# Recurrent gates as split products, with their weights in the weight stream

**Profile.** How to read it: one execution, slowest core, us unless ns; L and a number is a source line. 1 busy time by engine, 2 the same in 40 slices (tenths; PEclk the granted TensorE clock), 3 DMA queues, 4 the chain that set the end, 5 groups by cost and what they waited for, 6 DMA issues and landing times.

```text
span 1977.9 us, 25190 instructions
## 1 busy us (share of the span) xinstructions
PE 1915.3 (97%) x9036; PEld 1489.8 (75%) x9036; DVE 1065.6 (54%) x1709; ACT 787.7 (40%) x1249; POOL 143.7 (7%) x229
## 2 busy tenths in 40 slices
PE   7999999999999999999999999999999999999997
PEld 6767888888887777688888888655566877777776
DVE  6676644334455666644443356655656555655553
ACT  5466432212234444432312234555544344444431
POOL 2100000000000000000000000000002054531000
PEclk9999999999999999999999999999999999999998
DMA  6322222323322111222322232111212232322221
GB/s 235 116 89 99 93 96 95 117 76 97 102 98 75 65 55 62 76 96 95 112 90 86 98 111 78 43 43 52 88 64 77 91 91 76 87 75 76 85 82 70
DMA packets 48588, 173.81 MB, mean 88 GB/s; under 512 B 7360, under 2 KB 9536, under 8 KB 48384
## 3 DMA queue, kind: packets, MB, share of 16 engines
q1 hardware_dynamic: 41472, 160.53, 23.8%
q0 software_dynamic: 7040, 12.29, 2.4%
HBM read 168.58 MB, written 4.21 MB: 87 GB/s over the span
## 4 chain that ended last, share of the span: by engine, by line
PE 86%; DVE 7%; ACT 4%; issue 3%; DMA 1%; DVEq 0%; ACTq 0%; SPq 0%
PE ps L412 16%; PE ps L414 15%; PE ps L413 15%; PE sc L412 5%; PE sc L414 5%; PE sc L413 5%; PE tr L414 4%; PE tr L412 4%; PE tr L413 4%; PE sc L515 3%; PE ps L560 3%; PE tr L526 2%; DVE Wl L1243 1%; ACT Wh L854 1%; DMA Wr<-in_w 1%
## 5 line engine op out<-in xcount | busy, mean ns | idle before, releaser
L854 ACT ACTIVATE Wh<-Wr 128x1024 fp32r<-128x1024 f32 (+2 forms) x276 | 308.8, 1119 | 677.2 <-PE ps L414 314.3
L412 PE MATMUL ps<-Hh,Wh 128*128 128x512 f32 x1144 | 473.6, 414 | 0.3 <-DVE Wl L1243 0.2
L1243 DVE TENSOR_TENSOR Wl<-Wr,Wh 128x1024 fp32r<-128x1024 f32 (+2 forms) x276 | 361.9, 1311 | 199.2 <-ACT Wh L854 198.3
L414 PE MATMUL ps<-Hh,Wl 128*128 128x512 f32 x1144 | 447.8, 391 | 0.0
L413 PE MATMUL ps<-Hl,Wh 128*128 128x512 f32 x1144 | 446.4, 390 | 0.0
L412 PEld LDWEIGHTS ps<-Hh,Wh 128*128 128x128 f32 x1144 | 214.9, 188 | 77.8 <-issue 32.4
L414 PEld LDWEIGHTS ps<-Hh,Wl 128*128 128x128 f32 x1144 | 214.7, 188 | 47.3
L413 PEld LDWEIGHTS ps<-Hl,Wh 128*128 128x128 f32 x1144 | 215.4, 188 | 38.4 <-issue 0.5
L412 PE MATMUL sc<-Hh,Wh 128*128 128x512 f32 x424 | 167.1, 394 | 0.0
L414 PE MATMUL sc<-Hh,Wl 128*128 128x512 f32 x424 | 165.1, 389 | 0.0
L413 PE MATMUL sc<-Hl,Wh 128*128 128x512 f32 x424 | 165.0, 389 | 0.0
(11 more groups left out here) (228 smaller groups left out, 2412.9 us busy)
## 6 DMA issues: line engine op xcount, KB each, us to landing
Wr<-in_w SPq DMA_DIRECT2D x228, 512.0 KB, 3.4
Wr<-in_w SPq DMA_DIRECT2D x32, 768.0 KB, 4.3
Wr<-in_w SPq DMA_DIRECT2D x16, 640.0 KB, 3.8
scr<-in_rpb POOLq DMA_DIRECT2D x128, 24.0 KB, 2.1
X<-in_x SPq DMA_DIRECT2D x1, 2048.0 KB, 14.6
scr<-in_wri POOLq DMA_DIRECT2D x4, 512.0 KB, 3.7
out_t<-X SPq DMA_DIRECT2D x8, 256.0 KB, 2.1
scr<-d_rel POOLq DMA_DIRECT2D x8, 192.0 KB, 3.4
```

The costliest lines, as they stand in the source:

```text
L412: pe.matmul(bank[:, 0:n], hi, rh[:, k, :], start=(k == 0), stop=False)
L414: return pe.matmul(bank[:, 0:n], lo, rh[:, k, :], start=False, stop=(k == kc - 1))
L854: act.activation(Wh[:, slot, 0:kc * P], Wr[:, slot, 0:kc * P], ACT.Copy).then_inc(w_hi, 1)
L1243: dve.tensor_tensor(Wl[:, slot, w], Wr[:, slot, w], Wh[:, slot, w].bitcast(F32), ALU.subtract).then_inc(w_lo, 1)
```

**Timings so far.**

| what | value |
|---|---|
| time of the kernel, median of 3 | 1981.22 us |
| time of the profiled execution | 1979.59 us |
| its span | 1977.9 us |
| TensorE busy | 1915.3 us (97%) |
| VectorE busy | 1065.6 us (54%) |
| ScalarE busy | 787.7 us (40%) |
| GpSimd busy | 143.7 us (7%) |
| mean granted TensorE clock | 0.996 |
| mean of a VectorE split, 128x1024, first 260 us | 1.236 us |

**Reference program.**

```python
proj = h @ w_in                                  # [512, 2048]
gate = gelu(proj[..., :1024]); x_br = proj[..., 1024:]
xc = causal_depthwise_conv(x_br, conv_w, conv_b) # 4 taps
xg = xc.reshape(1, 512, 4, 256)
r = sigmoid(einsum("bsnc,ncd->bsnd", xg, w_r) + b_r)
i = sigmoid(einsum("bsnc,ncd->bsnd", xg, w_i) + b_i)
log_a = 8.0 * r * log_sigmoid(lam); a = exp(log_a)
u = sqrt(max(-expm1(2 * log_a), 0)) * (i * xc)
hs = linear_scan(a, u)                           # hs[t] = a[t] hs[t-1] + u[t]
mix = (hs * gate) @ w_out
```

**Modification.** The gate weights of a block become a fifth unit of its part of the weight stream: loaded by the same queue, split like the others, and used in three passes, with the convolution's output split in a high part (ScalarE) and a low part (VectorE). The gates move behind the block's fourth unit. The convolution's output gets a second buffer, the product of i with it goes from VectorE to GpSimd, and the order of work on ScalarE and VectorE is rewritten.

```diff
@@ -53,14 +53,17 @@
           ("sb_qkv", 8, 24), ("sb_out", 8, 8),
           ("gu1a", 8, 2 * FFA), ("down1a", FFA, 8), ("gu1b", 8, 2 * FFB), ("down1b", FFB, 8),
           ("even_in", 8, 28), ("even_out", MIXC, 8), ("odd_in", 8, 40), ("odd_out", MIXC, 8)]
-UNIT0, KC = {}, []
+UNIT0, KC = {}, [KD] * RB
 for _name, _k, _n in STREAM:
     UNIT0[_name] = len(KC)
     KC += [_k] * _n
 NUNITS = len(KC)
 
-HEAD = list(range(12)) + list(range(16, 32)) + list(range(12, 16))
-UNIT0["rg_in"], MEM_LAST = 12, 28
+HEAD = list(range(12))
+for _n in range(RB):
+    HEAD += [16 + 4 * _n + _q for _q in range(4)] + [-1 - _n]
+HEAD += list(range(12, 16))
+RG0, MEM_LAST = 12, 32
 assert all(n % 2 == 0 for _, _, n in STREAM)
 
 
@@ -191,8 +194,9 @@
 
         xp, xc, gr, gi = part(0, 2, 516), part(1032, 2, S), part(2056, 2, S), part(3080, 2, S)
         ga, gt, ge, hs, yr = part(4104, 2, S), part(5128, 2, S), part(6152, 2, S), part(7176, 2, S), part(8200, 2, S)
-        wri = scr[:, 9224:10248].rearrange("p (g k n) -> p g k n", g=2, k=2)
         a2, lt = part(10248, 2, S), part(11272, 8, 8)
+        conv_out = [xc, part(9224, 2, S)]
+        xc_h, xc_l = ([w[:, q, KD * P:MIXC * P] for q in range(2)] for w in (Wh, Wl))
 
         QT, KT, VT, Vn = part(0, 2, S), part(1024, 2, S), part(2048, 2, S), part(3072, 2, S)
         Pb = part(4096, 4, S)
@@ -277,7 +282,7 @@
 
             sp.dma_start(vec[:, :], a["vec"]).then_inc(v_in, 16)
             for pos, row in enumerate(HEAD):
-                load(pos, pos % 2, a["w8"][row])
+                load(pos, pos % 2, a["w8"][row] if row >= 0 else a["wri"][-1 - row])
                 if pos == 1:
                     for half in range(2):
                         ms = slice(4 * half, 4 * half + 4)
@@ -307,7 +312,6 @@
             for dst, src in ((ident[:, :], "ident"), (ones[:, :], "ones"),
                              (consts[:, :, :], "consts"), (tri_free[:, :], "tri_free"), (nmask[:, :], "nmask")):
                 pool.dma_start(dst, a[src]).then_inc(c_in, 16)
-            pool.dma_start(scr[:, 9224:10248], a["wri"][0]).then_inc(wri_in, 16)
 
             def store_mem(i):
                 layer, is_v, m = i // 8, (i // 4) % 2, i % 4
@@ -329,9 +333,10 @@
                     pool.tensor_tensor(acc[:, :], acc[:, :], sq[:, m % 2, :], ALU.add).then_inc(acc_ok, 1)
                 store_mem(i)
 
-            for n in range(1, RB):
-                pool.wait_ge(ri_mm, 4 * n)
-                pool.dma_start(scr[:, 9224:10248], a["wri"][n]).then_inc(wri_in, 16)
+            for n in range(RB):
+                pool.wait_ge(ri_ok, 4 * n + 4)
+                pool.wait_ge(xc_ok, 2 * n + 2)
+                pool.tensor_tensor(gi, gi, conv_out[n % 2], ALU.mult).then_inc(gx_ok, 1)
 
             for i in range(12, 16):
                 store_mem(i)
@@ -596,22 +601,28 @@
                     transpose_v(memV[(i - 1) % 2], 2)
 
 
-            u0 = UNIT0["rg_in"]
-
             def gates(n):
-                pe.wait_ge(wri_in, 16 * (n + 1))
-                pe.wait_ge(xc_ok, 2 * n + 2)
+
+                u = RG0 + 5 * n + 4
+                pe.wait_ge(w_lo, u + 1)
+                pe.wait_ge(xcl_ok, 2 * n + 2)
                 wait(pe, ri_ok, 4 * n)
                 if n == 0:
                     pe.wait_ge(v_ok, 4)
                 for t in range(4):
                     for k in range(2):
-                        mm = pe.matmul(ps[4 + t][:, :], wri[:, t // 2, k, (t % 2) * P:(t % 2 + 1) * P], xc[:, k, :],
-                                       start=(k == 0), stop=(k == 1))
-                    mm.then_inc(ri_mm, 1)
+                        c = 512 * (t // 2) + 256 * k + P * (t % 2)
+                        hi, lo = (w[:, u % 2, c:c + P] for w in (Wh, Wl))
+                        pe.matmul(ps[4 + t][:, :], hi, xc_h[k], start=(k == 0), stop=False)
+                        pe.matmul(ps[4 + t][:, :], hi, xc_l[k], start=False, stop=False)
+                        mm = pe.matmul(ps[4 + t][:, :], lo, xc_h[k], start=False, stop=(k == 1))
+                    if t < 3:
+                        mm.then_inc(ri_mm, 1)
+                mm.then_inc(w_used, 1)
 
             for n in range(RB):
                 for q in range(4):
+                    u = RG0 + 5 * n + q
                     if q < 2:
                         wait(pe, xe_ok, 2 * n + q - 1)
                     else:
@@ -619,12 +630,11 @@
                     if n == 0:
                         pe.wait_ge(taken, 9 + q)
                     if n == 0 and q == 0:
-                        unit(u0, 0, ps[0], ready=(h_ok, SPLITS["mix0"]),
+                        unit(u, u % 2, ps[0], ready=(h_ok, SPLITS["mix0"]),
                              after={1: lambda: mean_square("mix0", later=True), 6: lambda: spread("mix0")})
                     else:
-                        unit(u0 + 4 * n + q, q % 2, ps[q])
-                    if q == 2:
-                        gates(n)
+                        unit(u, u % 2, ps[q])
+                gates(n)
 
             def turn_mem(i):
                 pe.wait_ge(taken, i + 1)
@@ -1028,35 +1036,54 @@
                 act.wait_ge(m2_ok, n + 1)
                 act.activation(gt, gt, ACT.Sqrt).then_inc(mult_ok, 1)
 
+            def rg_split(n, q):
+                u = RG0 + 5 * n + q
+                split(u, u % 2, KD)
+
+            def xc_hi(n, q):
+                act.wait_ge(xc_ok, 2 * n + q + 1)
+                wait(act, w_used, RG0 + 5 * n)
+                act.activation(xc_h[q], conv_out[n % 2][:, q, :], ACT.Copy).then_inc(xch_ok, 1)
+
+            def rg_sigmoids(n):
+                for t in range(4):
+                    if t < 3:
+                        act.wait_ge(ri_mm, 3 * n + t + 1)
+                    else:
+                        act.wait_ge(w_used, RG0 + 5 * n + 5)
+                    act.activation((gr, gi)[t // 2][:, t % 2, :], ps[4 + t][:, :], ACT.Sigmoid,
+                                   bias=v_col(("b_r", "b_i")[t // 2], 2 * n + t % 2)).then_inc(ri_ok, 1)
+
             for n in range(RB):
-                for q in range(2):
-                    split(u0 + 4 * n + q + 2, q, KD)
-
                 if n:
-                    rg_decay(n - 1)
+                    rg_split(n, 1)
+                    rg_sigmoids(n - 1)
+                    rg_decay(n - 1, lambda: rg_split(n, 2))
+                else:
+                    act.wait_ge(lam_ok, 1)
+                    act.activation(lt[:, 1, :], lt[:, 0, :], ACT.Exp, scale=-1.0).then_inc(lam_e, 1)
+                    rg_split(n, 2)
+                rg_split(n, 3)
+                if n:
                     rg_root(n - 1)
-                split(u0 + 4 * n + 4, 0, kc_of(u0 + 4 * n + 4))
+                xc_hi(n, 0)
+                rg_split(n, 4)
+                xc_hi(n, 1)
                 if n:
                     rg_hi(n - 1)
-                for t in range(4):
-                    act.wait_ge(ri_mm, 4 * n + t + 1)
-                    act.activation((gr, gi)[t // 2][:, t % 2, :], ps[4 + t][:, :], ACT.Sigmoid,
-                                   bias=v_col(("b_r", "b_i")[t // 2], 2 * n + t % 2)).then_inc(ri_ok, 1)
-                split(u0 + 4 * n + 5, 1, KD)
-                if n == RB - 1:
-                    split(MEM_LAST + 2, 0, KD)
-                    rg_decay(n, lambda: split(MEM_LAST + 3, 1, KD))
-                    split(MEM_LAST + 4, 0, KD)
-                    store_v(12)
-                    rg_root(n)
-                    store_v(13)
-                    split(MEM_LAST + 5, 1, KD)
+                rg_split(n, 5)
                 for q in range(2):
                     act.wait_ge(gs_ok, 2 * n + q + 1)
                     act.activation(ge[:, q, :], ge[:, q, :], ACT.Gelu_apprx_tanh).then_inc(ge_ok, 1)
-                if n == 0:
-                    act.wait_ge(lam_ok, 1)
-                    act.activation(lt[:, 1, :], lt[:, 0, :], ACT.Exp, scale=-1.0).then_inc(lam_e, 1)
+            split(MEM_LAST + 1, 1, KD)
+            rg_sigmoids(RB - 1)
+            split(MEM_LAST + 2, 0, KD)
+            rg_decay(RB - 1, lambda: split(MEM_LAST + 3, 1, KD))
+            store_v(12)
+            split(MEM_LAST + 4, 0, KD)
+            rg_root(RB - 1)
+            store_v(13)
+            split(MEM_LAST + 5, 1, KD)
             store_v(14)
             store_v(15)
             rg_hi(RB - 1)
@@ -1512,21 +1539,21 @@
             for q in range(2):
                 dve.memset(xp[:, q, 0:3], 0.0).then_inc(pad_ok, 1)
             dve.wait_ge(pad_ok, 2)
-            u0 = UNIT0["rg_in"]
             dve.wait_ge(r_ok, SCALES["mix0"])
 
             def conv(n, q):
 
-                dve.wait_ge(w_used, u0 + 4 * n + q + 1)
+                out = conv_out[n % 2]
+                dve.wait_ge(w_used, RG0 + 5 * n + q + 1)
                 dve.tensor_tensor(xp[:, q, 3:3 + S], ps[q][:, :], rt[:, :], ALU.mult).then_inc(xe_ok, 1)
                 dve.wait_ge(xe_ok, 2 * n + q + 1)
-                wait(dve, ri_mm, 4 * n)
+                wait(dve, gx_ok, n - 1)
```

(49 more changed lines are left out.)

**Estimate beforehand.** TensorE sets the pace before the change, the ScalarE-VectorE string in blocks three and four after it. Gaining 1 to 3 us in the blocks and losing 5.1 less one in the tail gives about +2 us: 1983 us, range 1977.5 to 1989.

**Outcome.** About level: a run takes 0.22% more time than it did.

The changed kernel takes 1985.78 us, the kernel before 1981.51 us (medians of 12 runs each); the ratio is 1.0022, with a 95% interval from 1.0013 to 1.0032. It is slower by 4.3 us. Two of the changed kernel's twelve runs were slow (3139 and 2721 us, at a mean granted clock of 0.57 and 0.65); the ratio and its interval leave them out, and the median of the other ten is 1985.69 us. The profiled execution took 1985.71 us.

The account below looks back on a forecast made before the run.

Parts of the forecast that it names:

- no change with a lean to slower: Whole kernel: a sum of about +2 us; chances 0.17 for faster, 0.53 for within 0.2%, 0.30 for slower.
- the blocks: Recurrent mixer, first block's start to last gates: 115.5 to 117 us against 118 us, 1 to 3 us gained.
- the tail: Behind the last gates: memory units wait for all sigmoids, 5.1 us of idle TensorE, of which one us returns later.
- Gates shorter: Each block's gate products on TensorE: 5.5 us as 24 split passes instead of 7.10; about 9 us over four blocks.
- a string of handovers: ScalarE and VectorE in each block: about 30.8 to 31.5 us in program order, binding blocks three and four instead of TensorE.
- later waits for stored values: TensorE behind the last gates: one us of the 5.1 us idle time returns in these waits.
- the move of the product to GpSimd: In each block: GpSimd takes one product from VectorE, which gets a split of 1.24 us and two subtractions.

**Why the prediction was right, and what it undersized.**

The prediction said: no change with a lean to slower, 1983 us, between 1977.5 and 1989 us. Measured: 1985.78 us, slower by 0.22%, inside the range and just past the limit of 0.2% that it had called no change; the interval, 0.13 to 0.32%, spans that limit. Of its two parts, the blocks came out as forecast and the tail behind them cost almost twice as much; the number held because the range, 11.5 us wide, had room for that.

**The main cause of the loss** is TensorE's idle time of 7.1 us behind the last gate products and the half clock that follows it. Moving the gates behind each block's fourth unit left nothing for TensorE to do while the last four sigmoids ran, and ScalarE did two gelus, a weight split (its half of cutting weights into a high and a low part) and a table load ahead of them. With the sigmoids and the split put ahead of the gelus, and nothing else changed, the wait fell from 7.1 to 3.0 us and the kernel took 1981.27 us against 1982.44 us of the kernel before on the same chip: the loss of 4.3 us became a gain of 1.2 us. The loss is gone beyond the noise, but the gain is not clear of its interval (ratio 0.9985 to 1.0003).

**Gates shorter, blocks little shorter: right.** The prediction took about 9 us of shorter TensorE work over four blocks, and said that a string of handovers between ScalarE and VectorE (sigmoids, decay, root, scan, the block's output, and only then the split for the next block's first unit) would take most of it: 1 to 3 us gained up to the last gates. Measured: 2.0 us. TensorE waits 6.1 us for weight splits in the blocks, and a later block takes 30.0 us, against 29.5 before. The string had been put at 30.8 to 31.5 us, a little long.

**The tail: right in mechanism, too small.** The prediction took 5.1 us of idle time behind the last gates (a split 1.06, a table load 1.28, four sigmoids of 0.69) and gave one us back in later waits for stored values (0.8 measured), about 4 us in all. Measured: 7.6 us. Two terms were wrong.
- The wait is 7.1 us. The split, the table load and the sigmoids take 4.8 us of it (174.78 to 179.57), about as counted; the other 2.3 us (172.5 to 174.8) are the last two gelus and the scaling on VectorE that they wait for, which itself comes behind a weight split that ends at 172.93. The gelus stand ahead of the split in ScalarE's order, and were left out of the sum.
- The clock was left out altogether. The granted clock fell from 1.00 to 0.50, that is from 2.4 to 1.2 GHz, while TensorE was idle, and the first memory unit took 5.3 us instead of 2.9, the second about 0.4 us more than it should. With 30 products whose results are overwritten put in during the wait the clock stayed at 1.00 and the kernel took 2.8 us less against the kernel before. The Trainium skill, in "TensorE: Matmul & The Clock Gate" (What's actually happening), names an idle array as what brings the clock to 1.2 GHz; this trace agrees.

7.1 us of wait and 2.8 us of low clock are 9.9 us; the kernel before has a low clock of its own there, which cost it about 1.5 us (24 products from 188.08 to 192.53, where about 2.95 us is full speed), and waits 0.8 us longer for a stored value, which leaves 7.6 us, as measured.

**GpSimd's product: a visible collision, but not the cause.** The prediction counted the move of the product to GpSimd as relief of VectorE, and didn't see that both would block each other: a convolution operation of 0.55 us took 2.69 us beside it. That is the rival for the loss, and it falls. With the product later, the collision moved on to a weight split (2.93 us instead of 1.2) and the time did not fall (1987.23 us; the ratio's interval, 1.0021 to 1.0042, overlaps that of the changed kernel, 1.0013 to 1.0032). With the product back on VectorE nothing was slowed, and the kernel still took 1985.79 us, a ratio of 1.0020 against 1.0022: VectorE, ready sooner, waits for ScalarE's decay. The move to GpSimd neither gains nor loses here that these runs can tell; their intervals would hide about 2.5 us. The collision can reach the path, though: with TensorE's wait for the last sigmoids put behind the second memory unit, a split of 1.23 us took 2.53 us beside GpSimd's last product, and TensorE then waited for a value that VectorE scales behind that split.

**What stays open.** The idle time and the low clock were separated (the clock is worth 2 to 3 us), but the rest of the string in the blocks was not taken apart further: that it, not TensorE, sets the blocks' 30 us is read from the chain of waits and from the run without the collision, not from a run that shortens it. In the changed kernel that chain also passes through two of TensorE's units a block, 5.7 us each.

**What to carry to other kernels.**

When work is moved to the end of a stage, look at what the bottleneck engine does next and read the other engine's whole program up to the operation that lets it go on: each operation ahead of that one is idle time, also those that belong to something else. Ordering the release first (here four sigmoids ahead of two gelus) was worth 5.4 us, more than the shorter products gave (2.0 us up to the last gates). And price an idle stretch of TensorE with what comes after it: here 7.1 us of idle time cost some 2.8 us more at half clock.

**What the runs showed of the hardware.**

A VectorE operation that runs beside GpSimd's product of two SBUF tiles can be held until that ends: the convolution's first operation started with it at 119.56 and took 2.69 us (0.55 alone) beside a product of 2.40; a weight split started 0.54 us into the product and took 2.93 us (1.2 alone), and both ended about one own duration behind the product or less. The Trainium skill, in "SBUF — State Buffer" (Who interferes with whom), says that the two engines share a pair of ports which one instruction holds from start to end, also against a VectorE operation with two SBUF inputs; the split, which reads two SBUF tiles, agrees. The convolution's first operation reads one SBUF tile and columns of scalars, and why it is held no run here shows. An operation that reads PSUM and one SBUF tile was not held: in block two the convolution's scaling took 0.69 us in the middle of a product (timeline of the changed kernel):

```profile
89.49 2.40 POOL L339 TENSOR_TENSOR scr<-scr 128x1024 f32<-128x1024 f32 x1 [31.73 <-ACT scr L1054]
89.99 0.69 DVE L1548 TENSOR_TENSOR scr<-ps,rt 128x512 f32<-128x512 f32 x1 [3.06 <-PE ps L419]
```

The clock's fall outlasts the idle time: in the changed kernel it stood at 0.50 for another 6 us of work, in the kernel with the last sigmoids put ahead of the gelus it fell at about 176.4 us, when TensorE had worked again for 1.3 us after an idle stretch of 3.0 us.
